# Reciprocal roots of the norms and heads on GpSimd instead of ScalarE, with a newly planned instruction order

## The diff under test

The logarithm and the exponential of each reciprocal root (38 tiles of norms, 48 heads) become one GpSimd instruction, `tensor_tensor` with `ALU.pow` and the exponent -0.5. Epsilon is added ahead of it by VectorE: in the norms by the instruction that was there already, which now works on unscaled sums (the factor of the square root of 1,024 is folded into the norms' gains once at the start), in the heads by a new VectorE instruction `rq`. The new GpSimd instructions share their in-order engine with the issue of the weight transfers. The planner gets a cost for them, ranks per feed-forward pass for the gate and up matmuls, rank offsets for the steps of the heads, and other modes for some norms (in `MODE`, "p" pairs two tiles on VectorE ahead of the sum of means, "q" does so for the squares, "x" puts part of the norm's output on VectorE, "e" lets the sums begin on each pair of rows without waiting for all rows).

```diff
@@ -40,7 +40,8 @@
-UNIT = 0.4
+UNIT = [7.2, 0.6, 0.2, 0.5, 0.4, 0.7, 0.1, 0.3]
+HEAD = {'pe': 0.0, 'act': -0.7, 'dve': -0.2}
...
@@ -53,7 +54,7 @@
-MODE = {1: ("pqxe", "p"), 2: ("pqxe", "pqxe"), 3: ("pxe", "pe"), 4: ("p", "pe"), 5: ("e", "pqxe"), 6: ("px", "pqe"), 7: ("pe", "e")}
+MODE = {1: ('pqx', 'pqx'), 2: ('pqxe', 'pqx'), 3: ('pxe', 'pe'), 4: ('px', 'pe'), 5: ('pe', 'pe'), 6: ('pq', 'pqe'), 7: ('pe', 'e')}
...
@@ -229,6 +230,10 @@
+def pool_us(n):
+    return 0.25 + n * 0.0022
...
@@ -292,8 +297,7 @@
-        st("act", ("nln", s, i), act_us(n, 1), [("nvar", s, i)], [va], rank=0.1, tset="L")
-        st("act", ("nrs", s, i), act_us(n), [("nln", s, i)], [va], rank=0.1, tset="L")
+        st("pool", ("nrs", s, i), pool_us(n), [("nvar", s, i)], [va], rank=-1.0)
...
@@ -339,8 +343,8 @@
-                st("pe", ("gate", p, j, f), 8 * pe_us(n), [("ldgu", p, j)] + xb, [gu[j], bg_], rank=UNIT)
-                st("pe", ("up", p, j, f), 8 * pe_us(n), [("ldgu", p, j)] + xb, [gu[j], bu], rank=UNIT)
+                st("pe", ("gate", p, j, f), 8 * pe_us(n), [("ldgu", p, j)] + xb, [gu[j], bg_], rank=UNIT[p])
+                st("pe", ("up", p, j, f), 8 * pe_us(n), [("ldgu", p, j)] + xb, [gu[j], bu], rank=UNIT[p])
...
@@ -376,6 +380,9 @@
+        def st(eng, name, us, after=(), places=(), rank=0.0, **kw):
+            return P.step(eng, name, us, after, places, rank + HEAD.get(eng, 0.0), **kw)
...
@@ -431,8 +438,8 @@
-        st("act", ("rl", *k), act_us(n, 1), [("hb2", *k)], [b2, nest, X], rank=0.15, tset="L")
-        st("act", ("re", *k), act_us(n), [("rl", *k)], [X], rank=0.15, tset="L")
+        st("dve", ("rq", *k), dve_us(n), [("hb2", *k), ("qr", *k)], [b2, nest, X], rank=0.15)
+        st("pool", ("re", *k), pool_us(n), [("rq", *k)], [X], rank=-1.0)
...
@@ -1001,23 +1008,12 @@
-                act.activation(VA[:, :n], bank("nb1", s, i)[:, :n], AF.Square, scale=1.0 / D).then_inc(sem["nm2"], 1)
...
-            def nln(s, i):
-                n = TILES[s][i][1]
-                w8.wait_ge(*done("consts"))
-                w8.wait_ge(*done("nvar", s, i))
-                act.activation(VA[:, :n], VA[:, :n], AF.Ln, bias=cst[:, 0:1]).then_inc(sem["nln"], 1)
...
-            def nrs(s, i):
-                n = TILES[s][i][1]
-                w8.wait_ge(*done("nln", s, i))
-                act.activation(VA[:, :n], VA[:, :n], AF.Exp, scale=-0.5).then_inc(sem["nrs"], 1)
+                act.activation(VA[:, :n], bank("nb1", s, i)[:, :n], AF.Square, scale=D ** -0.5).then_inc(sem["nm2"], 1)
...
-                w8.wait_ge(*done("ldv"))
+                w8.wait_ge(sem["vG"], 1)
...
@@ -1104,18 +1101,6 @@
-            def rl(i, h):
-                n = HT[i][1]
-                w8.wait_ge(*done("consts"))
-                w8.wait_ge(*done("hb2", i, h))
-                w8.wait_ge(*done("qr", i, h))
-                act.activation(HSB[slot("hs", i, h)]["qs"][:, :n], bank("hb2", i, h)[:, :n], AF.Ln, bias=cst[:, 3:4]).then_inc(sem["rl"], 1)
...
-            def re(i, h):
-                q = HSB[slot("hs", i, h)]["qs"][:, :HT[i][1]]
-                w8.wait_ge(*done("rl", i, h))
-                act.activation(q, q, AF.Exp, scale=-0.5).then_inc(sem["re"], 1)
...
@@ -1185,14 +1171,18 @@
-                dve.memset(cst[:, 0:1], LN_EPS)
+                dve.memset(cst[:, 0:1], -0.5)
...
-                dve.memset(cst[:, 2:3], 1.0)
-                dve.memset(cst[:, 3:4], 16384.0 * LN_EPS).then_inc(sem["consts"], 1)
+                dve.memset(cst[:, 2:3], 1.0).then_inc(sem["consts"], 1)
...
-                dve.tensor_scalar(vecsA[:], vecs[:, 0:96], ALPHA, None, ALU.mult).then_inc(sem["vA"], 1)
+                dve.tensor_scalar(vecsA[:, 0:LNB], vecs[:, 0:LNB], ALPHA * D ** 0.5, None, ALU.mult)
+                dve.tensor_scalar(vecsA[:, LNB:96], vecs[:, LNB:96], ALPHA, None, ALU.mult).then_inc(sem["vA"], 1)
+                w8.wait_ge(*done("vA"))
+                dve.tensor_scalar(vecs[:, 0:LNB], vecs[:, 0:LNB], D ** 0.5, None, ALU.mult)
+                dve.tensor_scalar(vecs[:, CLGO:CLGO + 8], vecs[:, CLGO:CLGO + 8], D ** 0.5, None, ALU.mult).then_inc(sem["vG"], 1)
...
@@ -1266,7 +1256,7 @@
-                dve.scalar_tensor_tensor(VA[:, :n], bank("nb2", s, i)[:, :n], 1.0 / D, VA[:, :n], ALU.mult, ALU.subtract).then_inc(sem["nvar"], 1)
+                dve.scalar_tensor_tensor(VA[:, :n], bank("nb2", s, i)[:, :n], D * LN_EPS, VA[:, :n], ALU.add, ALU.subtract).then_inc(sem["nvar"], 1)
...
@@ -1415,6 +1406,12 @@
+            def rq(i, h):
+                n = HT[i][1]
+                w8.wait_ge(*done("hb2", i, h))
+                w8.wait_ge(*done("qr", i, h))
+                dve.tensor_scalar(HSB[slot("hs", i, h)]["qs"][:, :n], bank("hb2", i, h)[:, :n], 16384.0 * LN_EPS, None, ALU.add).then_inc(sem["rq"], 1)
...
@@ -1572,7 +1569,20 @@
-            take = dict(ldgu=ldgu, lddn=lddn, ldin=ldin, ldout=ldout, ldp1=ldp1, ldp2=ldp2, ldid=ldid, ldrm=ldrm)
+            def nrs(s, i):
...
+                n = TILES[s][i][1]
+                w8.wait_ge(*done("consts"))
+                w8.wait_ge(*done("nvar", s, i))
+                pool.tensor_tensor(VA[:, :n], VA[:, :n], cst[:, 0:1].to_broadcast([128, n]), ALU.pow).then_inc(sem["nrs"], 1)
...
+            def re(i, h):
+                q = HSB[slot("hs", i, h)]["qs"][:, :HT[i][1]]
+                w8.wait_ge(*done("consts"))
+                w8.wait_ge(*done("rq", i, h))
+                pool.tensor_tensor(q, q, cst[:, 0:1].to_broadcast([128, HT[i][1]]), ALU.pow).then_inc(sem["re"], 1)
...
+            take = dict(nrs=nrs, re=re, ldgu=ldgu, lddn=lddn, ldin=ldin, ldout=ldout, ldp1=ldp1, ldp2=ldp2, ldid=ldid, ldrm=ldrm)
```

More of the change, by code:

```diff
@@ L572 @@
 BANK_READ_BY = {"gate": "silu", "up": "hmul", "down": "dadd", "oproj": "oadd", "p2": "p2add", "pg": "tanh", "pa": "glu", "hq": "qs", "hf": "fb",
-                "hv": "vt", "htr": "kT", "hsc": "scm", "hu": "km4", "hg": "gs", "ho": "om", "hb2": "rl", "nb2": "nvar"}
+                "hv": "vt", "htr": "kT", "hsc": "scm", "hu": "km4", "hg": "gs", "ho": "om", "hb2": "rq", "nb2": "nvar"}
 class Engine:
@@ L684, in build_nc @@
         stores = ("stss", "stp", "stcs", "stcp", "sty")
-        sem = {k: es.enter_context(nc.semaphore(f"s_{k}")) for k in P.of_kind if k not in dma_kinds and k != "ldx" and k != "stss"}
+        sem = {k: es.enter_context(nc.semaphore(f"s_{k}")) for k in [*P.of_kind, "vG"] if k not in dma_kinds and k != "ldx" and k != "stss"}
         load_sem = {(r, x): es.enter_context(nc.semaphore(f"s_{r}{x}")) for r, n in (("gu", 3), ("dn", 4), ("ws", 2), ("ss", 2), ("o_ss", 2)) for x in range(n)}
@@ L1171, in cs @@
                 t0, n = CT[i]
+                w8.wait_ge(sem["vG"], 1)
                 w8.wait_ge(*done("nmul", 7, i, c // 2 * 2))
                 act.activation(xbf[:, c, t0:t0 + n], z_at(7, i, c // 2 * 2)[:, c % 2, :], AF.Silu, bias=vc(CLBO + c), scale=vc(CLGO + c)).then_inc(sem["cs"], 1)
-            take = dict(lbe=lbe, casta=casta, silu=silu, ncopy=ncopy, nsq=nsq, nsqf=nsqf, nm2=nm2, nln=nln, nrs=nrs, nxa=nxa, nxr=nxr, nya=nya, qs=qs, fb=fb,
-                        vt=vt, ln=ln, dd=dd, ep=ep, en=en, kT=kT, gs=gs, sq=sq, rl=rl, re=re, tanh=tanh, gl=gl, hin=hin, hout=hout, tap0=tap0, wb=wb, cs=cs)
+            take = dict(lbe=lbe, casta=casta, silu=silu, ncopy=ncopy, nsq=nsq, nsqf=nsqf, nm2=nm2, nxa=nxa, nxr=nxr, nya=nya, qs=qs, fb=fb,
+                        vt=vt, ln=ln, dd=dd, ep=ep, en=en, kT=kT, gs=gs, sq=sq, tanh=tanh, gl=gl, hin=hin, hout=hout, tap0=tap0, wb=wb, cs=cs)
             for kind, *key in P.order["act"]:
@@ L1498, in vector_program @@
             take = dict(ones=ones_, consts=consts, vA=vA, lbs=lbs, castv=castv, alph=alph, hmul=hmul, dadd=dadd, npair=npair, nsqp=nsqp, nvar=nvar, nsub=nsub, nmul=nmul,
-                        nxv=nxv, nyv=nyv, s0=s0, scz=scz, km=km, scan=scan, sub=sub, qr=qr, kr=kr, scm=scm, km4=km4, sc=sc, st=st, krs=krs, om=om, ob=ob, oadd=oadd,
+                        nxv=nxv, nyv=nyv, s0=s0, scz=scz, km=km, scan=scan, sub=sub, qr=qr, kr=kr, scm=scm, km4=km4, sc=sc, st=st, krs=krs, rq=rq, om=om, ob=ob, oadd=oadd,
                         flip=flip, hz=hz, glu=glu, wtap=wtap, wred=wred, tap=tap, p2add=p2add)
```

## What the kernel has to compute

```python
ALPHA = (2 * DEPTH) ** 0.25

def layer_norm(x, g, b):
    xf = x.astype(jnp.float32)
    mu = jnp.mean(xf, -1, keepdims=True)
    var = jnp.mean(jnp.square(xf - mu), -1, keepdims=True)
    return ((xf - mu) * lax.rsqrt(var + LN_EPS) * g + b).astype(x.dtype)

def swiglu(x, w_gate, w_up, w_down):
    return (jax.nn.silu(x @ w_gate) * (x @ w_up)) @ w_down

# hgrn2_mixer, the end of each head (o is what the recurrence gives)
    o = o * lax.rsqrt(jnp.mean(jnp.square(o), -1, keepdims=True) + RMS_EPS) * norm_g
    o = o.reshape(bsz, t, D_MODEL) * jax.nn.silu(g.astype(jnp.float32))
    return o.astype(x.dtype) @ w_out, s

# trunk: layer i, mixer hgrn2 for i = 0 and the causal convolution for i = 1
    x = layer_norm(ALPHA * x + 0.5 * swiglu(x, ...), ...)
    x = layer_norm(ALPHA * x + mixer(x), ...)
    x = layer_norm(ALPHA * x + 0.5 * swiglu(x, ...), ...)
```

## Baseline

| what | value |
|---|---|
| time, median of 3 runs | 3547.23 us (3538.39 to 3736.28) |
| the profiled execution, time | 3543.01 us |
| its span on the slowest core | 3541.4 us |
| granted TensorE clock, mean of that core | 0.979 |
| TensorE matmuls busy | 3359.9 us (95%) |
| VectorE busy | 2219.0 us (63%) |
| ScalarE busy | 1398.9 us (40%) |
| GpSimd busy | 247.3 us (7%) |
| TensorE's share of the chain of work that ended last | 81% |

### One profiled run, no edit

How to read it: one execution, slowest core, us unless ns; L and a number is a source line. 1 busy time by engine, 2 the same in 40 slices (tenths; PEclk the granted TensorE clock), 3 DMA queues, 4 the chain that set the end, 5 groups by cost and what they waited for, 6 DMA issues and landing times.

```text
span 3541.4 us, 63491 instructions; the slowest of 8 cores (3522.7 to 3541.4 us)
## 1 busy us (share of the span) xinstructions
PE 3359.9 (95%) x20524; PEld 1875.6 (53%) x20524; DVE 2219.0 (63%) x3989; ACT 1398.9 (40%) x2418; POOL 247.3 (7%) x470
## 2 busy tenths in 40 slices
PE   7999999999779999989999999989998999998998
PEld 4555555555445565555555554545554555554454
DVE  2233754566666654262223898897998998996225
ACT  2111566666766562151112613553227224134113
POOL 0000000000000000000000000000000000000000
PEclk9999999999889999999999999999999999998999
DMA  7455567664444556333343575645554345435443
GB/s 140 66 87 89 81 106 128 108 115 77 84 84 84 97 99 112 66 53 53 58 71 60 96 93 84 114 84 98 106 96 78 55 84 94 76 60 115 79 78 94
DMA packets 85297, 310.11 MB, mean 88 GB/s; under 512 B 12656, under 2 KB 25456, under 8 KB 74736
## 3 DMA queue, kind: packets, MB, share of 16 engines
q0 software_dynamic: 67104, 285.41, 47.7%
q1 hardware_dynamic: 17872, 20.63, 2.1%
HBM read 580.92 MB, written 10.46 MB: 167 GB/s over the span
## 4 chain that ended last, share of the span: by engine, by line
PE 81%; DVE 5%; issue 5%; DMA 4%; ACT 4%; SPq 0%; DVEq 0%; ACTq 0%; POOLq 0%
PE ps L766 77%; DMA GU<-wgu 2%; PE ps L848 1%; DMA WS<-win 1%; DVE xres L1286 1%; PE ps L818 1%; DVE xres L1248 1%; DVE arena L1489 1%; PE ps L803 1%; DMA WS<-wp 1%; DVE xres L1280 1%; ACT xres L1030 1%; ACT xbf L1022 0%; SPq L1587 0%; DMA xres<-x 0%
## 5 line engine op out<-in xcount | busy, mean ns | idle before, releaser
L766 PE MATMUL ps<-xbf,GU 128*128 128x392 bf16 (+2 forms) x10240 | 1861.3, 342 | 82.4 <-ACT xbf L1022 21.9
L766 PEld LDWEIGHTS ps<-xbf,GU 128*128 128x128 bf16 x10240 | 1001.0, 98 | 884.0 <-issue 112.4
L766 PE MATMUL ps<-H,DN 128*128 128x392 bf16 (+2 forms) x5120 | 927.7, 339 | 4.3 <-DVE H L1238 4.0
L968 ACT ACTIVATE SG<-ps 128x392 f32<-128x392 f32 (+2 forms) x640 | 329.0, 517 | 1460.1 <-PE ps L766 1453.0
L1238 DVE TENSOR_TENSOR H<-SG,ps 128x392 bf16<-128x392 f32 (+2 forms) x640 | 374.9, 587 | 691.8 <-PE ps L766 652.0
L766 PEld LDWEIGHTS ps<-H,DN 128*128 128x128 bf16 x5120 | 497.4, 98 | 399.5 <-issue 10.6
L1489 DVE SCALAR_TENSOR_TENSOR arena<-arena,vecs_sb 128x384 f32<-128x384 f32 (+1 forms) x1200 | 705.2, 642 | 5.4
L1248 DVE SCALAR_TENSOR_TENSOR xres<-ps,xres 128x448 f32<-128x448 f32 (+2 forms) x640 | 377.3, 590 | 304.3 <-PE ps L766 300.2
L766 PE MATMUL ps<-xbf,WS 128*128 128x384 bf16 (+4 forms) x2304 | 377.8, 314 | 15.7 <-issue 7.1
L766 PEld LDWEIGHTS ps<-xbf,WS 128*128 128x128 bf16 x2304 | 191.2, 98 | 174.4 <-issue 33.3
L1515 POOL DMA_DIRECT2D GU<-wgu x256 | 135.7, 530 | 2103.5 <-PE ps L766 2047.9
(11 more groups left out here) (121 smaller groups left out, 1781.5 us busy)
## 6 DMA issues: line engine op xcount, KB each, us to landing
GU<-wgu POOLq DMA_DIRECT2D x256, 512.0 KB, 6.4
DN<-wdn POOLq DMA_DIRECT2D x128, 512.0 KB, 10.8
WS<-win POOLq DMA_DIRECT2D x40, 1024.0 KB, 9.9
WS<-wp POOLq DMA_DIRECT2D x30, 1024.0 KB, 9.4
WS<-wout POOLq DMA_DIRECT2D x10, 1024.0 KB, 9.7
xres<-x SPq DMA_DIRECT2D x4, 896.0 KB, 13.2
y<-xres SPq DMA_DIRECT2D x8, 448.0 KB, 2.6
xres<-x SPq DMA_DIRECT2D x4, 784.0 KB, 21.7
```

Source lines behind the costliest of these rows:

```text
L766: ins = pe.matmul(out, left(k), right(k), start=k == 0, stop=k == 7)
L968: act.activation(sg_at(p, j, f), bank("gate", p, j, f)[:, :n], AF.Silu).then_inc(sem["silu"], 1)
```

## Measured

Change in run time: +140.5%.

The changed kernel takes 8669.0 us (median of 4 runs, 8480.59 to 8820.21) against 3543.18 us before (median, with a fourth run beside the three of the table): a ratio of 2.4054, 95% interval 2.3955 to 2.4153. Two of the changed kernel's four runs and one of those before fell in a slower state of the chip, and the ratio compares the others alone, for the changed kernel 8480.59 and 8559.37 us. The forecast was 3518 us, within 3485 to 3552 us. The profiled execution took 8480.59 us, with a span of 8479.1 us on its slowest core.

What follows compares the result with a forecast made beforehand. TensorE was taken to bound the kernel, with only some of its 181.5 us of waiting winnable. Terms: 15 + 15 - 5 = 25 us less, near 3520 us; predicted 3518 us, range 3485 to 3552 us.

Steps and rivals of the forecast that it cites:

- the price of the exponentiation: In a norm on GpSimd: 1.4 us for 512 columns by the planner's new formula, chain about 1.7 us shorter than 3.2 us.
- a slow power as the other side: GpSimd's power several times slower, or behind a blocked weight load: norms end 5 us or more later, total about 3590 us.
- The bound: TensorE, busy for 3359.9 of 3541.4 us, bounds the kernel; only some of its 181.5 us of waiting can be won.
- The expected gain of 25 us: Whole kernel: 15 us from waits after norms plus 15 us from heads' waits, less 5 us of added costs.
- The waits that the forecast had named: TensorE's waits after norms, 21.9 and 12.5 us, and inside heads, 21.1 and 10.7 us: 66.2 us together.
- those inside the heads: TensorE's waits of 21.1 and 10.7 us in the heads; perhaps 15 us given back by fewer loads and the new order.
- About 100 fewer table loads: On ScalarE, around norms and heads: about 100 loads fewer at 1.28 us each, some 130 us of ScalarE, mostly hidden.
- the same 15 us: The heads' waits: fewer loads between SiLUs and heads, together with the new order, may give back 15 us.
- GpSimd's queue behind weight transfers: Roots on GpSimd queue behind weight transfers; with VectorE's added instructions counted as a cost of perhaps 5 us.
- VectorE's 48 added instructions: In the heads: 29 us of VectorE work, each at half of a 1.23 us multiply; part of the 5 us cost.

## Looking back

### Why the prediction was wrong

**The main cause.** GpSimd's elementwise exponentiation costs 0.34 us and 0.1594 us for each column: 81.95 us for 512 columns. The 86 of them are busy for 5005.9 us, more than the whole kernel took before (3541.4 us), so no order could have hidden them. With the operation alone exchanged for a multiply, and a constant put in the root's place, they were busy for 70.9 us and the kernel took 3472.45 us instead of 8669.0 (8480.59 in its fastest run). With the exponentiation kept and the order of before put back it took 8532.67 us.

**The step that failed** is the price of the exponentiation. The forecast took "1.4 us for the exponentiation, as the planner's new formula prices 512 columns", and made a norm's chain 1.7 us shorter by it. Measured are 81.95 us, some 59 times as much, and the chain went from 3.2 to 82.1 us. No row of the profile before had any exponentiation on GpSimd, only issues of transfers and four short fills. The formula came with the change and was no measurement. The forecast did name a slow power as the other side, but sized it at 5 us more for each norm and 3590 us in all; that was a guess with no row under it, and the size was what mattered.

**The bound.** The forecast said that TensorE bounds the kernel and that only some of its 181.5 us of waiting can be won. This held for gains and says nothing of losses. An engine that is 7% busy can become the bound when work is moved to it: GpSimd went from 247.3 to 5257.1 us, and TensorE's share fell from 95% to 43%.

**The other group's matmuls** were meant to fill the time while a norm or a head waits. They did not, and the forecast's case of a slow power, each norm 5 us later, had left this out. VectorE is in order, so its multiply with the root held back the other group's product of SiLU and up for 79.5 us at a time, and TensorE waited for those products for 989.1 us in 23 waits.

**The expected gain of 25 us** was real in its mechanism and too small in its size, once the price is taken away. With a multiply of 1.14 us in the exponentiation's place the kernel is 2.05% faster than before (1.88% to 2.22%), about 73 us. The waits that the forecast had named did shrink: TensorE's waits for activations after norms were 34.4 us before and 17.5 + 1.6 = 19.1 us there, so 15 us as forecast; those inside the heads were 31.8 us before and 3.3 + 3.0 = 6.3 us there, so 25 us instead of 15. One wait grew, from 1.9 to 18.8 us: that for the sums of two tiles that VectorE makes ahead of the norms' means. With the new order alone it grew too, to 35.3 us. The rest came from smaller waits and from TensorE's own time: its busy time fell from 3359.9 to 3339.6 us at a granted clock of 0.989 for 0.979. In that trace 52 of 20496 matmul records are missing, so how the rest divides is not settled. About 100 fewer table loads were forecast, 89 were measured (201 to 112).

**The new order** was counted as part of the same 15 us. With the roots left on ScalarE it took 3555.31 us, a ratio of 1.0029 (1.0018 to 1.0041), so it gives nothing back by itself. With the same ranks and modes, moving the roots away from ScalarE at the price of a multiply took the time from 3555.31 to 3472.45 us, by 82.9 us. Whether that move would gain as much with the ranks and modes of before is open, as no kernel with the cheap operation ran with them.

**GpSimd's queue behind weight transfers** was counted by the forecast with VectorE's added work at 5 us together. VectorE's 48 added instructions were busy for 24.7 us, near the 29 us that were estimated. In the changed kernel TensorE waited for gate and up weights for 15.1 us, hardly more than the 10.7 us before. It became a cost only when the planner was given 0.34 us + 0.1594 us for each column as the price: then it was 838.3 us, as the weight loads are issued from the same in-order queue and stood behind the exponentiations, and the kernel still took 7306.92 us.

### What to carry to other kernels

An operation that no row of the profile shows has no price yet: measure one instruction of it at two sizes before its work is moved, since a cost formula in the change is a claim and not a measurement. Multiply the price by the count and hold it against the span; 86 instructions of 58 us (5005.9 / 86) are beyond any schedule. Relieving ScalarE of the logarithm and exponential, together with the new order, is worth 2% here, but only with an operation of about 1 us in their place. That was measured with a multiply and a constant; no run has a true root at that price.

### What the runs showed of the hardware

On GpSimd the operation, not the form, sets the time. The same `tensor_tensor` with two f32 operands, one of them broadcast, took 1.136 us for 512 columns as a multiply and 82.0 us as an exponentiation, 72 times as long. The only exponent that ran was -0.5. The Trainium skill, "GPSIMD Engine Reference", section "Elementwise — side-by-side cycle accounting", states about 2.6 cycles at 1.2 GHz for each element of a two-input addition; an estimate from it is 1.11 us for 512 columns, and the multiply's trace agrees with 1.136 us. By the same clock the exponentiation's 159.4 ns for a column, measured here, would be 191 cycles, an estimate, some 74 times those 2.6.

TensorE's granted clock was lower in the changed kernel, where TensorE was idle for most of the time, and its matmuls took longer. The same view of three kernels, the changed one, the one before and the one with the multiply in turn, shows the stretch from 1000 to 3000 us. The columns are its length, the busy us of TensorE, of its weight loads, of VectorE, ScalarE and GpSimd, each with its instructions, the granted clock, the busy share of the DMA engines and GB/s:

```profile
1000.00:3000.00 2000.00, 462.23 (x2825) 243.34 (x2823) 280.10 (x524) 220.57 (x363) 1649.08 (x80) 0.60 0.13 21
```

```profile
1000.00:3000.00 2000.00, 1927.43 (x11587) 1081.99 (x11586) 1390.82 (x2431) 785.66 (x1340) 140.01 (x265) 0.99 0.49 83
```

```profile
1000.00:3000.00 2000.00, 1960.32 (x11788) 1102.51 (x11804) 1453.77 (x2561) 657.25 (x1184) 178.66 (x307) 1.00 0.49 85
```

TensorE is busy for 462 of 2000 us in the first, at a mean granted clock of 0.60, so mostly at the lower of its two levels, 1.2 of 2.4 GHz. In the two rows that follow, both of the changed kernel, eight gate and up matmuls with no long wait ahead took 1.68 us, and eight of the same form right behind a wait of 75.73 us took 3.14 us:

```profile
1730.75 1.68 PE L773 MATMUL ps<-xbf,GU 128*128 128x448 bf16 x8
...
1818.12 3.14 PE L773 MATMUL ps<-xbf,GU 128*128 128x448 bf16 x8 [75.73 <-DVE H L1228]
```

By the whole span TensorE's busy time rose from 3359.9 to 3628.5 us for nearly the same matmuls, 269 us, which is small beside the 5005.9 us. The Trainium skill, "TensorE: Matmul & The Clock Gate", section "What's actually happening", says that the default state is throttled and that activity releases it; the clock of these rows agrees, 0.60 where TensorE is busy for 462 us of the stretch and 0.99 where it is for 1927.
